# Attention scores in three rounded passes of split queries and keys, in place of plain float32 matmuls

**Trace summary.** The page is one execution under the profiler, slowest core; times in us unless marked ns, Lnnn a source line. Parts: engine busy times, 40 slices in busy tenths (PEclk is TensorE's granted clock), DMA queues, the critical chain, the costliest instruction groups (busy, mean ns, idle before and its releaser), DMA issues.

```text
span 1583.9 us, 21470 instructions
## 1 busy us (share of the span) xinstructions
PE 1547.2 (98%) x7712; PEld 1237.7 (78%) x7712; DVE 896.5 (57%) x1437; ACT 571.4 (36%) x874; POOL 207.8 (13%) x263
## 2 busy tenths in 40 slices
PE   8999999999999999999999999999999999999997
PEld 5876676788888888888787778766788888888885
DVE  6128567565666665333863652346566788887233
ACT  4234456544323333223324413236544332332221
POOL 1548112100000000000002362232100000000000
PEclk9999999999999999999999999999999999999999
DMA  7423112342322323232222241251342232223221
GB/s 245 148 88 107 61 54 72 109 147 93 107 93 93 106 92 114 92 104 77 82 104 99 101 131 54 75 205 67 143 144 94 93 105 94 93 98 121 97 91 71
DMA packets 58100, 164.72 MB, mean 104 GB/s; under 512 B 11936, under 2 KB 12200, under 8 KB 57904
## 3 DMA queue, kind: packets, MB, share of 16 engines
q1 hardware_dynamic: 52784, 158.07, 28.9%
q10 hardware_dynamic: 5248, 5.74, 1.2%
HBM read 148.83 MB, written 14.96 MB: 103 GB/s over the span
## 4 chain that ended last, share of the span: by engine, by line
PE 89%; DVE 5%; DMA 2%; ACT 2%; issue 1%; ACTq 0%; POOL 0%; SPq 0%; DVEq 0%; POOLq 0%
PE banks L1686 26%; PE banks L1688 26%; PE banks L1687 26%; PE banks L1785 2%; PE banks L1796 2%; PE banks L1825 2%; DMA w_raw<-in_w_in 1%; PE banks L2102 0%; PE banks L2081 0%; ACT w_hi L790 0%; PE banks L2093 0%; PE banks L2023 0%; PE banks L2066 0%; DMA w_raw<-in_w_mix 0%; PE banks L1992 0%
## 5 line engine op out<-in xcount | busy, mean ns | idle before, releaser
L1686 PE MATMUL banks<-h_hi,w_hi 128*128 128x512 f32 x1312 | 531.9, 405 | 9.2 <-POOL w_lo L561 4.5
L1688 PE MATMUL banks<-h_hi,w_lo 128*128 128x512 f32 x1312 | 513.3, 391 | 0.0
L1687 PE MATMUL banks<-h_lo,w_hi 128*128 128x512 f32 x1312 | 513.2, 391 | 0.0
L790 ACT ACTIVATE w_hi<-w_raw 128x1024 fp32r<-128x1024 f32 (+1 forms) x226 | 249.3, 1103 | 474.5 <-PE banks L1688 412.6
L1686 PEld LDWEIGHTS banks<-h_hi,w_hi 128*128 128x128 f32 x1312 | 247.6, 189 | 95.9 <-issue 28.9
L1687 PEld LDWEIGHTS banks<-h_lo,w_hi 128*128 128x128 f32 x1312 | 247.8, 189 | 53.3 <-issue 5.1
L1688 PEld LDWEIGHTS banks<-h_hi,w_lo 128*128 128x128 f32 x1312 | 247.3, 188 | 53.0
L553 DVE TENSOR_TENSOR w_lo<-w_raw,w_hi 128x1024 fp32r<-128x1024 f32 (+1 forms) x168 | 217.9, 1297 | 82.6 <-ACT w_hi L790 82.5
L561 POOL TENSOR_TENSOR w_lo<-w_raw,w_hi 128x256 fp32r<-128x256 f32 x232 | 177.3, 797 | 380.2 <-ACT w_hi L790 380.0
L1686 PE MATMUL banks<-act_hi,w_hi 128*128 128x512 f32 x352 | 136.9, 389 | 0.0
L1687 PE MATMUL banks<-act_lo,w_hi 128*128 128x512 f32 x352 | 136.9, 389 | 0.0
(11 more groups left out here) (291 smaller groups left out, 1739.1 us busy)
## 6 DMA issues: line engine op xcount, KB each, us to landing
w_raw<-in_w_up SPq DMA_DIRECT2D x88, 512.0 KB, 3.5
w_raw<-in_w_fill SPq DMA_DIRECT2D x44, 512.0 KB, 3.5
w_raw<-in_w_down SPq DMA_DIRECT2D x32, 704.0 KB, 4.0
late_scratch<-stage SPq DMA_DIRECT2D x44, 256.0 KB, 2.0
w_raw<-in_w_mix SPq DMA_DIRECT2D x16, 512.0 KB, 4.3
sg<-late_scratch SPq DMA_DIRECT2D x16, 512.0 KB, 3.8
w_raw<-in_w_out SPq DMA_DIRECT2D x16, 512.0 KB, 3.5
w_raw<-in_w_in SPq DMA_DIRECT2D x13, 512.0 KB, 3.5
```

The costliest lines, as they stand in the source:

```text
L790: act.activation(w_hi[:, c.slot, 0:kt * P], w_raw[:, c.slot, 0:kt * P], ACT.Copy)\
L1686: pe.matmul(dst, w_h, hi[:, kr, :], start=first and n == 0, stop=False)
L1687: pe.matmul(dst, w_h, lo[:, kr, :], start=False, stop=False)
L1688: mm = pe.matmul(dst, w_l, hi[:, kr, :], start=False, stop=last and n == len(ks) - 1)
```

**Old kernel.**

- median of 3 runs: 1585.39 us (1584.78 to 1585.86)
- the profiled execution, its own time: 1585.66 us
- its span, from first to last instruction: 1583.9 us
- mean granted TensorE clock: 0.993 of full speed

**Task.**

```python
# block 1: native sparse attention; 512 tokens and 8 selection blocks, so every block is selected,
# and the selected and the windowed branch are both causal attention over all earlier tokens
s = jnp.einsum('bqgrd,bgqkld->bgrqkl', qc, ksel) * scale   # selected branch, 2 key groups of 4 heads
p = masked_softmax(s, m_sel, (-2, -1))
...
s = jnp.einsum('bqgrd,bkgd->bgrqk', qc, kwc) * scale       # windowed branch
p = masked_softmax(s, m_win, -1)
# block 2: chunk-band attention with a relative bias, 8 heads
s = jnp.einsum('bqhd,bkhd->bhqk', qc, kc).astype(jnp.float32) * scale + bias
```

**Patch.** The tiles of queries and keys are split into a rounded high part and a rounded low part, and each score matmul becomes three rounded passes into the same PSUM columns: high x high, low x high, high x low. Within a pass the two halves follow each other. Each split is a rounding copy on ScalarE (`high_part`) and a subtraction on VectorE (`low_part`, which waits for the copy): 6 tiles in block 1 and 8 in block 2. Those for the first query tile and its keys are made ahead of each attention: in block 1 after `gate_t` on ScalarE and ahead of `pooling(dve, 2)` on VectorE, in block 2 after the value copies. The window keys follow the pooled products (`yp_hi`, `yp_lo`). Those for the next query tile are made in the first unit of the tile before (`AHEAD`), after the filler of that unit on both engines. TensorE waits for the low parts at each unit. The parts lie in memory that is free by then, for block 2 in place of the tiles. A semaphore is also saved: `gather_made` becomes one more count of `blk_done`.

```diff
+        k1_hi = [area(f"k1_hi{b}", [P, T], F32R, at_) for b, at_ in enumerate((28, 90))]
+        k1_lo = area("k1_lo", [P, 2, T], F32R, 24)
...
+        qk2_lo = area("qk2_lo", [P, 8, T], F32R, 0)
...
+        SPLIT1 = [(p1[:, 4, :], o1_hi[:, 0, :], o1_lo[:, 0, :]), (p1[:, KS, :], k1_hi[0], k1_lo[:, 0, :]),
+                  (p1[:, KW, :], k1_hi[1], k1_lo[:, 1, :])] + \
+                 [(p1[:, 4 + j, :], o1_hi[:, j, :], o1_lo[:, j, :]) for j in range(1, 4)]
+        SPLIT2 = [part for j in range(4) for part in (
+            (p2b[:, j, :], ob_hi[:, j, :], qk2_lo[:, j, :]), (p2b[:, 4 + j, :], ob_lo[:, j, :], qk2_lo[:, 4 + j, :]))]
+        SPLITS = (SPLIT1, SPLIT2)
+        SPLIT_AT = (0, len(SPLIT1))
+        AHEAD = ([[2 + j] for j in range(1, 4)], [[2 * j, 2 * j + 1] for j in range(1, 4)])
+
+        def ahead_of(a, b, s):
+
+            j = s // a.per_tile
+            return AHEAD[b][j] if s % a.per_tile == 0 and j < 3 else []
...
+                    for t in ahead_of(a, b, s):
+                        high_part(b, t)
...
+            def high_part(b, n):
+                src, hi, _ = SPLITS[b][n]
+                act.activation(hi[:, :], src, ACT.Copy).then_inc(split_high, 1)
...
             serve("turn", 2)
 
+            act.wait_ge(n_sum, 6)
+            high_part(0, 0)
+            high_part(0, 1)
             serve("compress", 0)
...
+            high_part(0, 2)
             serve("compress", 4)
...
-            attention(att2, serve)
+            act.wait_ge(qkv_in["q"], 16)
+            high_part(1, 0)
+            act.wait_ge(qkv_in["k"], 16)
+            high_part(1, 1)
+            attention(att2, 1, serve)
...
+            def low_part(b, n):
+                src, hi, lo = SPLITS[b][n]
+                dve.wait_ge(split_high, SPLIT_AT[b] + n + 1)
+                sub(lo[:, :], src, hi[:, :]).then_inc(split_low, 1)
...
                     if s < n + 3:
                         serve("unit", s)
+                    for t in ahead_of(a, b_, s):
+                        low_part(b_, t)
...
             for n in (1, 2):
                 serve("turn", n)
+            low_part(0, 0)
+            low_part(0, 1)
             dve.wait_ge(pooled, sum(POOL_STEPS[:2]))
             pooling(dve, 2)
             serve("compress", 0)
...
+            low_part(0, 2)
             serve("compress", 4)
...
             for v in range(4):
                 serve("turn", v)
+            low_part(1, 0)
+            low_part(1, 1)
...
                         j, blocks, b = a.pairs[s]
+                        q, k = keys(j, b)
+                        pe.wait_ge(split_low, SPLIT_AT[b_] + max(q, k) + 1)
+                        _, q_hi, q_lo = SPLITS[b_][q]
+                        _, k_hi, k_lo = SPLITS[b_][k]
                         for m, i, off, w in a.members(s):
-                            for half in range(2):
-                                if m == 0:
-                                    wait(pe, a.masked, a.half_done(s - 1, half))
-                                mm = pe.matmul(banks[:, BS + half, off:off + w], q_tile(j)[rows(half), i * P:(i + 1) * P],
-                                               k_tile(j, b)[rows(half), 0:w], start=True, stop=True)
-                                if m == len(blocks) - 1:
-                                    mm.then_inc(a.scored, 1)
+                            for n_, (q_, k_) in enumerate(((q_hi, k_hi), (q_lo, k_hi), (q_hi, k_lo))):
+                                for half in range(2):
+                                    if m == 0 and n_ == 0:
+                                        wait(pe, a.masked, a.half_done(s - 1, half))
+                                    mm = pe.matmul(banks[:, BS + half, off:off + w],
+                                                   q_[rows(half), i * P:(i + 1) * P], k_[rows(half), 0:w],
+                                                   start=n_ == 0, stop=n_ == 2)
+                                    if m == len(blocks) - 1 and n_ == 2:
+                                        mm.then_inc(a.scored, 1)
...
-            attention(att1, lambda j: p1[:, 4 + j, :], lambda j, b: p1[:, KS + b, :],
+            attention(att1, 0, lambda j, b: (2 + j if j else 0, 1 + b),
...
-            attention(att2, lambda j: p2b[:, j, :], lambda j, b: p2b[:, 4 + j, :],
+            attention(att2, 1, lambda j, b: (2 * j, 2 * j + 1),
```

More of the change, by code:

```diff
@@ L430, in two_blocks @@
         pad_zero, blk_zero = sem("pad_zero"), sem("blk_zero")
-        gather_made = sem("gather_made")
         pooled = sem("pooled")
@@ L488, in two_blocks @@
         oa_h, oa_l = sem("oa_h"), sem("oa_l")
+        split_high, split_low = sem("split_high"), sem("split_low")
         LATE_BANK = (1, 1)
+        SPLIT1 = [(p1[:, 4, :], o1_hi[:, 0, :], o1_lo[:, 0, :]), (p1[:, KS, :], k1_hi[0], k1_lo[:, 0, :]),
[9 more added lines that the diff above has]
+            return AHEAD[b][j] if s % a.per_tile == 0 and j < 3 else []
         KEY_BANK = (BO, BS)
@@ L884, in inverse_roots, with attention @@
                         behind[n]()
-            def attention(a, serve=None):
+            def attention(a, b, serve=None):
                 n = len(a.pairs)
@@ L1021, in _ @@
                     "p (a b) -> p a b", a=4), ACT.Copy).then_inc(s_act, 1)
-            attention(att1, serve)
+            attention(att1, 0, serve)
             serve()
@@ L1257, in ffn, with attention @@
                 rest(FK - 1, 1, FK)
-            def attention(a, mask, serve, gated_=False):
+            def low_part(b, n):
+                src, hi, lo = SPLITS[b][n]
+                dve.wait_ge(split_high, SPLIT_AT[b] + n + 1)
+                sub(lo[:, :], src, hi[:, :]).then_inc(split_low, 1)
+            def attention(a, b_, mask, serve, gated_=False):
                 n = len(a.pairs)
@@ L1373, in _ @@
                 by_sixteen(p1[:, KC + c, :], c, 0, 32).then_inc(blk_done, 1)
-            dve.tensor_reduce(gather[:, :], ident.rearrange("p (q n) -> p n q", q=4), AXX, ALU.add).then_inc(gather_made, 1)
+            dve.tensor_reduce(gather[:, :], ident.rearrange("p (q n) -> p n q", q=4), AXX, ALU.add).then_inc(blk_done, 1)
             tiles = [(t, param("q_gain")) for t in (4, 5, 6, 7)] + [(KS, param("k_gain", 1, 1)),
@@ L1466, in _ @@
                 .then_inc(s_dve, 1)
-            attention(att1, lambda j, half, w: const("causal")[:, T - w:T], serve, True)
+            attention(att1, 0, lambda j, half, w: const("causal")[:, T - w:T], serve, True)
             merge("mix1", 0, sg1, mt1, mix1_hi, mix1_lo)
@@ L1663, in _ @@
                 serve("turn", v)
+            low_part(1, 0)
+            low_part(1, 1)
             dve.wait_ge(blk_zero, 3)
-            attention(att2, lambda j, half, w: rel[:, 2 * j + half, w - 1::-1], serve)
+            attention(att2, 1, lambda j, half, w: rel[:, 2 * j + half, w - 1::-1], serve)
             merge("mix2", 1, sg2, mt2, mix2_hi, mix2_lo)
@@ L1785, in turn, with attention @@
                 return pe.transpose(dst, src, ident[0:n, 0:n])
-            def attention(a, q_tile, k_tile, v_tile, first_values, fill):
+            def attention(a, b_, keys, v_tile, first_values, fill):
                 n = len(a.pairs)
@@ L1887, in add_parts @@
                 pe.wait_ge(c_act, 1)
-                pe.wait_ge(gather_made, 1)
+                pe.wait_ge(blk_done, 6)
                 for c in range(2):
```

**Forecast.** TensorE, busy 98% of the span, was taken to bound the kernel, except ahead of the first attention. Waits of 15.1 us less 2.4 gained gave +12.7 on 1585.66, so 1598.4 us, range 1590.5 to 1606.5.

**Effect.** Change in run time: +1.1%.

The change made the kernel slower: 1604.01 us (median of four runs, 1598.89 to 1604.99) against 1585.62 beside it, a ratio of 1.011 with a 95% interval of 1.0093 to 1.0126, or 18.4 us. I had said 1598.4, slower with 0.91, within 1590.5 to 1606.5. Sign and range held; the point was 5.6 us low.

What follows compares the result with a forecast made beforehand.

Steps and rivals of the forecast that it cites:

- TensorE's part: Scores of both attentions: three rounded passes replace four, saving 2.9 us, counted as 2.4 because units waiting for masks gain nothing.
- Rivals 1, 2 and 3: Narrow passes cost as much as four, 1602 or 1613 (0.13); heads run serially, 1618 (0.05); weight loads not hidden, 1610 (0.03).
- The lead-in: Stretch ahead of the first attention: low parts waiting for ScalarE delay pooling(2) on VectorE, making TensorE 4.4 us late.
- Attention 1: First attention: splits for later query tiles delay masks on VectorE, so scores wait 1.9, 1.0 and 0.1 us.
- Attention 2: Second attention: splits ahead of it and within it make TensorE wait 1.9, 2.0, 1.4 and 2.4 us.
- The start: Beginning of the second attention: two high copies and the key's low part come before the first scores, 1.9 us.
- Unit 0's term: Second attention: two copies and subtractions delay masks, scores 2.9 to 3.5 us late, counted as 2.0 after recovery.
- Unit 3: Second attention, the splits made in this unit: masks finish later and the scores needing them wait 1.4 us.
- unit 6: Second attention, the splits made in this unit: ob_hi moves behind two highs, masks behind two lows; 2.4 us.
- the lower clock: TensorE at 1.2 GHz after a wait, costing 1.6 us; new waits may pay it once or twice, counted only in the range.
- Rival 4: Not slower: VectorE's waits never reach TensorE, as splits are asked for a tile ahead; 1583 to 1586, chance 0.09.

**Why the prediction was right, and where it was short.**

*TensorE's part.* Right: 0.11 and 0.12 us for the narrow passes give 0.21 + 3 x 0.23 = 0.90 for a unit of 128 and 256, and it took 0.885; the 512-wide one took 0.89 for 0.90, the 384-wide one 0.725 for 0.72. The gain is 3.2 by the units and 3.5 by the runs, for the 2.9 less 0.5 that I counted. Rivals 1, 2 and 3 needed dearer units and are out, and so is what that one sentence of the Trainium skill, taken alone, would have made of the weight loads.

*The lead-in.* 4.4 predicted; 4.4 by the run that moves it, though that holds some of the longer slow stretch too: the idling itself rose by 3.6. gate_t and the start of pooling(2) came as told, less the offset of 0.9. The copy that opens pooling(2) did not pay the penalty of the memset that I had put down for it: it took 0.81 us, not about 2.

*Attention 1.* 3.0 predicted, 3.7 measured: unit 2 waited 2.27 us for the 1.9, unit 8 only 0.3 instead of 1.0, and a slow stretch followed the first. That the two sums are close is luck, since the stretch was in neither term.

*Attention 2.* 7.7 predicted, 11.1 measured by the run that moves it. The start was exact: 2.62 of waiting for 0.69 before, 1.9. Unit 0's term was too small: I put 2.0 down, letting the units behind give back a part of the 2.9 to 3.5, and the scores of unit 2 waited 3.57; the subtractions of 0.80 and 1.20 beside GpSimd's products are in that. Unit 3 came out at 1.65 for 1.4, unit 6 at 1.84 for 2.4.

*Where the 5.6 us went.* In the profiled execution the kernel was 19.3 slower for the 12.7 predicted, 6.6 short. The waits were not short in sum: 3.6, 2.4 and 8.7 us and 0.4 elsewhere make the 15.1 that I had as 4.4, 3.0 and 7.7, and that the errors cancel is luck. The passes gained 3.2 for 2.4. So the mis-sized term is the lower clock. I wrote that the new waits "may pay it once or twice", at 1.6 each, and put it into the range and nothing of it into the sum. Three waits in attention 2 and one in attention 1 paid it, and the lead-in a little longer: 7.4 us. The range held because it had room for that.

*Rival 4* (the waits never reach TensorE) is wrong for the change and describes the run with all moves: 1583.27, where it had said 1583 to 1586. It was the order of the copies and subtractions, not the splits, that cost the time.

What stays open is the price of the lower clock by itself: filled waits show that it goes, at a gain of 4 to 7 us, and which waits it follows varies from one execution to the next. How much of the waits is GpSimd's hindrance of the subtractions was not tried.

**What to carry to other kernels.**

An operand that is wanted three units later may still be made too soon: what counts is what stands behind its making on the same engine. Put each half of a split where its engine idles, the consumer a unit behind the producer as in the moved versions, and read the gaps from the timeline first. And put a TensorE wait of some us into the sum twice, as idling and as a likely stretch at half clock behind it: of the five waits above 1.6 us in the change's two attentions, four had one. Where the wait can't go, work that nobody reads keeps the clock.

**What the hardware showed beyond this.**

Matmuls on the two halves of the array's rows do not need to be neighbours in the program to run side by side: with the heads apart, passes three places from each other in the order of kernel.py start together, and the unit takes 0.90 us, where five pass times and the fixed part would make 5 x 0.23 + 0.21 = 1.36. The Trainium skill (TensorE: Matmul & The Clock Gate, Part 3: Packing small matmuls — row/col tiling) has matmuls start and end strictly in program order; the records of this run are not in the order of kernel.py. No trace here shows where that order is given up, ahead of the engine or in it; if ahead of it, the two do not contradict each other.
